# Score products of two attention stages, issued for two units at a time

**Profiler page.** How to read it: one execution, slowest core, us unless ns; L and a number is a source line. 1 busy time by engine, 2 the same in 40 slices (tenths; PEclk the granted TensorE clock), 3 DMA queues, 4 the chain that set the end, 5 groups by cost and what they waited for, 6 DMA issues and landing times.

```text
span 1757.9 us, 21690 instructions
## 1 busy us (share of the span) xinstructions
PE 1652.6 (94%) x7491; PEld 1313.7 (75%) x7511; DVE 886.5 (50%) x1111; ACT 792.5 (45%) x870; POOL 943.9 (54%) x431
## 2 busy tenths in 40 slices
PE   7889997899999989999998999999999999999997
PEld 5666775677777758887876688877888787768886
DVE  4543355777777753335377433354333654343333
ACT  4522333577766644433543444344444433244433
POOL 4235432699899945554625455545555440145553
PEclk9985997999999989999999999999999995799999
DMA  9430442599999955555530665555655550045550
GB/s 326 148 110 10 132 136 84 190 339 344 305 344 333 343 170 177 186 191 167 192 120 5 230 200 187 191 167 177 193 180 191 170 193 21 13 163 173 190 167 24
DMA packets 218845, 315.60 MB, mean 180 GB/s; under 512 B 14352, under 2 KB 170784, under 8 KB 218656
## 3 DMA queue, kind: packets, MB, share of 16 engines
q1 hardware_dynamic: 212832, 301.21, 51.6%
q10 hardware_dynamic: 5952, 13.59, 2.2%
HBM read 313.71 MB, written 1.05 MB: 179 GB/s over the span
## 4 chain that ended last, share of the span: by engine, by line
PE 74%; POOL 11%; issue 6%; DVE 6%; ACT 2%; DMA 0%; POOLq 0%; DVEq 0%; ACTq 0%
PE psum L511 16%; PE psum L513 15%; PE psum L512 15%; POOL sb_w_lo L2103 11%; PE psum L633 4%; PE psum L634 4%; PE psum L635 4%; PE psum L855 3%; PE psum L888 3%; PE psum L871 2%; PE psum L533 2%; PE psum L617 1%; ACT sb_w_hi L1121 1%; PE psum L527 1%; PE psum L859 1%
## 5 line engine op out<-in xcount | busy, mean ns | idle before, releaser
L2103 POOL TENSOR_TENSOR sb_w_lo<-sb_raw,sb_w_hi 128x768 fp32r<-128x768 f32 x284 | 864.1, 3056 | 612.9 <-ACT sb_w_hi L1121 612.9
L1457 DVE TENSOR_TENSOR sb_w_lo<-sb_raw,sb_w_hi 128x1280 fp32r<-128x1280 f32 x284 | 492.3, 1734 | 430.1 <-ACT sb_w_hi L1121 429.9
L1121 ACT ACTIVATE sb_w_hi<-sb_raw 128x2048 fp32r<-128x2048 f32 x284 | 542.1, 1912 | 245.3 <-PE psum L635 113.9
L511 PE MATMUL psum<-sb_w_hi,sb_x_hi 128*128 128x512 f32 x1344 | 540.0, 402 | 18.2 <-DVE sb_x_lo L1479 12.9
L513 PE MATMUL psum<-sb_w_hi,sb_x_lo 128*128 128x512 f32 x1344 | 526.4, 392 | 0.0
L512 PE MATMUL psum<-sb_w_lo,sb_x_hi 128*128 128x512 f32 x1344 | 526.1, 391 | 0.0
L511 PEld LDWEIGHTS psum<-sb_w_hi,sb_x_hi 128*128 128x128 f32 x1344 | 254.3, 189 | 83.7 <-DVE sb_x_lo L1479 17.8
L513 PEld LDWEIGHTS psum<-sb_w_hi,sb_x_lo 128*128 128x128 f32 x1344 | 253.6, 189 | 54.6
L512 PEld LDWEIGHTS psum<-sb_w_lo,sb_x_hi 128*128 128x128 f32 x1344 | 254.4, 189 | 50.0
L633 PE MATMUL psum<-sb_w_hi,sb_h_hi 128*128 128x512 f32 x352 | 137.3, 390 | 6.0 <-DVE sb_h_lo L1665 6.0
L634 PE MATMUL psum<-sb_w_lo,sb_h_hi 128*128 128x512 f32 x352 | 137.0, 389 | 0.0
(11 more groups left out here) (268 smaller groups left out, 1525.2 us busy)
## 6 DMA issues: line engine op xcount, KB each, us to landing
sb_raw<-ffn_wg SPq DMA_DIRECT2D x88, 512.0 KB, 4.0
sb_raw<-ffn_wu SPq DMA_DIRECT2D x88, 512.0 KB, 5.0
sb_raw<-ffn_wd SPq DMA_DIRECT2D x88, 512.0 KB, 4.1
sb_raw<-w_expert_gate SPq DMA_DIRECT2D x64, 512.0 KB, 3.8
sb_raw<-w_expert_up SPq DMA_DIRECT2D x64, 512.0 KB, 4.9
sb_raw<-w_expert_down SPq DMA_DIRECT2D x64, 512.0 KB, 4.3
sb_raw<-w_in SPq DMA_DIRECT2D x24, 512.0 KB, 10.7
sb_raw<-diff_w_in SPq DMA_DIRECT2D x24, 512.0 KB, 4.6
```

The source lines that it names most:

```text
L511: pe.matmul(bank, xh, wh, start=first, stop=False)
L1121: act.activation(w_hi[:, n % SPLIT, :], raw[:, n % RAW, :], ACT.Copy).then_inc(hi_done, 1)
L1457: dve.tensor_tensor(w_lo[:, n % SPLIT, 0:LO_V], raw[:, n % RAW, 0:LO_V], w_hi[:, n % SPLIT, 0:LO_V].bitcast(F32), ALU.subtract).then_inc(l ...
L2103: pool.tensor_tensor(w_lo[:, n % SPLIT, LO_V:CHUNK], raw[:, n % RAW, LO_V:CHUNK], w_hi[:, n % SPLIT, LO_V:CHUNK].bitcast(F32), ALU.subtrac ...
```

**Starting point.**

- Median of the timed runs: 1765.49 us (1764.17 to 1767.41, 3 runs)
- Profiled execution, first to last instruction (span): 1757.9 us
- Median of the timed runs less that span: 7.6 us
- PE busy in the span: 1652.6 us (94%)
- DVE, ACT, POOL busy: 886.5, 792.5, 943.9 us
- Mean granted clock of PE, as a share of 2.4 GHz: 0.948
- Differential stage, first score product to the first product after the stage: 905.66 to 949.97 us
- Neighbourhood stage, the same: 1453.46 to 1522.05 us

**Computes.**

```python
# differential attention: 8 heads, two score maps of 64 dimensions per head
sc = jnp.einsum('bqhcd,bshcd->bhcqs', qb, k).astype(jnp.float32) * scale
p = jax.nn.softmax(sc, axis=-1)
a = (p[:, :, 0] - lam * p[:, :, 1]).astype(v.dtype)
return jnp.einsum('bhqs,bshe->bqhe', a, v)          # values of 128 dimensions

# neighbourhood attention: 16 heads of 64 dimensions, a bias and a window per row
sc = jnp.einsum('bqhd,brqjhd->bhqrj', q_row, k_win).astype(jnp.float32) * scale
sc = sc + bias.astype(jnp.float32)[None]
p = jax.nn.softmax(sc.reshape(b, nh, GRID_W, kh * kw), axis=-1)
return jnp.einsum('bhqrj,brqjhd->bqhd', p, v_win)   # values of 64 dimensions
```

**Change tried.** Scores of two units in one call.

For the two stages named "diff" and "na" the function `score_pair(n)` takes the place of `score(n)` and `score(n + 1)`. It issues the first map of both units and then the second map of both, so that neighbouring products use different halves of the rows and different PSUM banks. It is called ahead of the loop for units 0 and 1 and then at every even `n` for units `n + 2` and `n + 3`. The two other attentions of the program keep `score`.

```diff
--- before.py
+++ after.py
@@ -860,6 +860,20 @@
                                              start=False, stop=True)
                     last.then_inc(scores, 1)
 
+                def score_pair(n):
+
+                    if n >= 4:
+                        pe.wait_ge(probs_done, u0 + n - 2)
+                    for j in range(2):
+                        for half in range(2):
+                            i, p = units[n + half]
+                            m = score_map(name, p, j)
+                            last = pe.matmul(psum[:, (u0 + n + half) % 4, j * S:j * S + S],
+                                             rows_of(qT, m, slice(i * P, i * P + P)),
+                                             rows_of(kT, m, slice(0, S)), start=True, stop=True)
+                            if j == 1:
+                                last.then_inc(scores, 1)
+
                 def turn_probs(n):
                     i, p = units[n]
                     u = u0 + n
@@ -896,11 +910,18 @@
                 pe.wait_ge(k_out, QKT0[name] + QKT_BANKS[name])
                 pe.wait_ge(proj_out0, PROJ_AT[last_proj] + 1)
                 pe.wait_ge(proj_out1, PROJ_AT[last_proj] + 1)
-                score(0)
-                score(1)
+                paired = name in ("diff", "na")
+                if paired:
+                    score_pair(0)
+                else:
+                    score(0)
+                    score(1)
                 for n in range(len(units)):
                     if n + 2 < len(units):
-                        score(n + 2)
+                        if not paired:
+                            score(n + 2)
+                        elif n % 2 == 0:
+                            score_pair(n + 2)
                     turn_probs(n)
                     if n >= 1:
                         apply(n - 1)
```

**Effect.** Faster: a run takes 1.8% less time than it did.

| | before | after |
|---|---|---|
| Median of the timed runs | 1764.83 us (1763.66 to 1767.41, 4 runs) | 1733.49 us (1731.15 to 1735.96, 4 runs) |
| Profiled execution, span | 1757.9 us | 1731.6 us |
| Mean granted clock, share of 2.4 GHz | 0.948 | 0.959 |
| Differential stage, as in the table above | 44.3 us | 40.3 us (905.56 to 945.90) |
| Neighbourhood stage | 68.6 us | 44.5 us (1449.74 to 1494.28) |

The ratio of the times is 0.9822, with a 95% interval of 0.9808 to 0.9836. The forecast was 1731 us; the time lies 2.5 us above it and inside its own range. Not all of its terms came out, as the last sections show.

The account below looks back on a forecast made before the run. PE was taken to set the pace, DVE close behind; gains of 2.6 (differential) and 31.6 us (neighbourhood) off the 1757.9 us span gave 1723.7, plus 7.6 to the median: 1731 us, own range 1725 to 1739.

Parts of the forecast that it names:

- The overlap in the loop: Both stages' loops: score products in the two row halves run at once, a pair taking 1.11 us instead of 2.12.
- The rival without overlap: Loop products run one after another, a pair of scores stays at 2.12 us, time near 1765 us; chance 0.05.
- The wait of the pair: Paired scores wait for exponentials of unit n - 1, already awaited by earlier transposes on PE; adds nothing.
- DVE as the bound of the differential stage: Differential stage: DVE needs 4.71 us per pair against PE's 4.07, so DVE sets the pace; gain 2.6 us.
- Seven pairs by 0.37: Differential stage: units 2 to 15 make seven pairs, each saving 0.37 us, together 2.6 us.
- the odd piece: Differential stage: DVE's single 1.69 us piece at 939.96 in the chain, assumed unchanged.
- The rival of a fall to 1.2 GHz here: Differential stage: PE's new idle time drops the clock, 7.74 us per pair, time near 1773 us; chance 0.06.
- The level of the second stage: Neighbourhood stage: mostly 2.4 GHz with pairs, net gain 31.6 us of 68.6; chance 0.64.
- a charge of 1.5 us for a short fall: Neighbourhood stage: allowance for a short clock fall, between nothing and one pair at the low level, 3.3 us.
- the sum at full clock: Neighbourhood stage at 2.4 GHz throughout: its pieces add up to 35.5 us, a gain of 33.1.
- The rival of the low level throughout: Neighbourhood stage stays at 1.2 GHz for all or most, gain 11.4 us there, 1739 to 1753 us; chance 0.25.
- The distance of 7.6 us around the span: Whole kernel: the timed median stands 7.6 us above the profiled span, carried over unchanged to reach 1731 us.

Follow-up runs that it names:

- experiment 6: The kernel of experiment 3 with DVE's copies of odd units' turned probabilities in the differential stage given to ACT; 1723.55 us.
- experiment 3: The kernel after, with five zero products ahead of the neighbourhood stage's first transposes and two ahead of the second; 1729.51 us.
- experiment 7: The kernel of experiment 6 plus five and three zero products ahead of the neighbourhood stage's products with the values of units 13 and 15; 1718.5 us.
- experiments 1 and 4: The kernel after with paired scores issued unit by unit, 1734.83 us; the kernel after with the differential stage unpaired, 1735.51 us.
- experiment 2: The kernel before, single scores, with five zero products in the neighbourhood stage's first wait for exponentials; 1733.55 us.
- experiment 5: The kernel before, with the neighbourhood stage's score products over 128 rows instead of 64, so output differs; 1731.3 us in one run.

**Why the prediction came out, and where it did not.**

**The overlap in the loop: right.** A pair of scores was priced at 1.11 us and takes 1.06 to 1.16 at full clock, 2.01 at the low level where four records took 2.00. The rival without overlap fell. The wait of the pair added nothing that a bracket shows.

**DVE as the bound of the differential stage: right in kind, low in size.** The period was put at 4.71 us and is 4.67, and experiment 6 shows the cause by taking a copy away. The gain was put at 2.6 us and is 4.0. "Seven pairs by 0.37" was not how it came (units 2 and 3 have their scores at the head, so the loop has six pairs of scores, as the forecast counts them for the other stage): five pairs gained 5.08 - 4.67 = 0.41 each, 2.0 together; the stage's head, up to the DVE maxima at 916.50 before and 915.81 after, gave 10.84 - 10.25 = 0.6; the odd piece "left as it is" shrank from 1.69 to 0.51, 1.2 less; and the last 0.2 came at the stage's end. In both kernels this piece ends with the operation that POOL was at when it began (last section), and the paired stage meets POOL at another one; the times show this in every trace, but no run changed POOL's work. The rival of a fall to 1.2 GHz here did not occur: PEclk is 1.00 over the whole stage.

**The level of the second stage: the direction right, one term far too small.** The forecast took the higher level as the likelier, with a charge of 1.5 us for a short fall, at most one pair's 3.3. The fall lasted 20.5 us, close to three pairs. Its price is the 8.1 us by which experiment 3 is shorter. This is the step that failed: the gain of the stage was put at 31.6 and is 24.1, and of the 7.5 missing the charge explains 8.1 - 1.5 = 6.6 and the sum at full clock (35.5 against 36.4 in experiment 3) another 0.9. That sum itself held: experiment 7, without either fall, takes 35.1, so the 0.9 is best put down to the second fall below. The reason given for the short fall, that no half-height product stands alone any more, was not shown either; experiments 1 and 4 give the same 20.5 us with other orders and other places in time, and experiment 2 shows single half-height products at the full level from start to end. What they do to a level that has fallen is shown only by contrast: 61 us low with single scores in a fully busy PE, 20.5 with pairs, in three traces out of three. A stage that the change leaves alone fits the first half of this: in the attention of the first block, whose loop holds single products of 64 and of 8 rows (lines 855 and 859), the kernel after has PE busy in 41.00 of 41.00 us at a PEclk of 0.50 (130 to 171 us). There the level came back about 5.7 us behind the last of these products, but in the trace of experiment 3 about 11.5 us behind it, so their end alone does not set the moment. Why it comes back with pairs, and after just that length, stays open; so does whether the full-height products of experiment 5 would bring it back, as it never fell there.

The rival of the low level throughout drew on the Trainium skill, TensorE: Matmul & The Clock Gate, Part 4: transposes do not count as PE-busy in the same way. Here a stage of 64 transposes ran at 2.4 GHz to its end in experiments 2 and 5 (PEclk 1.00 over 35.70 and 35.10 us), so the transposes alone did not decide the level. Nor did they keep it from rising: in the trace of experiment 3 it rose within a run of 16 transposes (line 830) that were PE's only work from 128.22 us on, behind 1.39 us without any (PEclk 0.50 from 129 to 130 us, 1.00 from 131 to 132). For these transposes the measurement speaks against the rule.

**The stage's end: not seen.** The second low stretch of 6.8 us, behind a wait of 1.14 us for DVE's copy, stood in no step. In the profile the work behind the stage took 1.5 us more than before, and zero products in the wait removed the stretch in experiment 7.

**The distance of 7.6 us around the span: wrong, and it hid the miss.** The forecast added the distance between the median and the profiled span as if it were constant. The profiled execution of the kernel after took 1733.44 us by its own time for a span of 1731.6, so what lies around a span is 1.8 us. The other executions of the kernel before have spans of 1754.7 to 1763.8, with the same 1.8 around them: the profiled one, at 1757.9, was merely among the quicker. With 1.8 the sum would have been 1725.5, which is 8 us too fast; the 5.8 us too much in this term covered most of the 6.6 too little in the clock's charge. The total was near the mark because two errors cancelled. The same spread makes the change look larger by the medians (31.3 us) than by the two profiles (26.3).

**What to carry to other kernels.**

When the same instructions take twice as long in one stage as in another, look at the granted clock first, and then at the wait where it fell: filling that one wait with 1.25 us of products of zeros was worth as much (1733.55 us) as the whole reordering (1733.49). A step that speeds PE beside an engine that is nearly as busy is worth the difference of the two periods (0.41 us of 1.01 here), so price the second engine before the first, and move its work too (the stage 4.7 us shorter in experiment 6). Compare a sum that is made on one profiled execution with that execution's own time, and don't carry its distance to a median of others as if it lay around the span.

**What the hardware showed that I had not expected.**

- A fallen clock can stay down under full load: 61.4 us at 1.2 GHz with PE busy in all of it and single half-height scores in the loop. With pairs the level came back after 20.5 us in the traces of all three kernels in which it fell at the first wait.
- Putting products of 64 rows between products of 128 has a price. A unit takes 2.48 us with half-height scores and 2.20 with full-height ones at the same clock. The Trainium skill says in TensorEngine Tiling (Array Packing), section Key Properties, that changing the tiling mode drains the engine; the trace agrees, with about 0.28 us per unit, though no run separates a drain from other costs of the change. Pairs halve the number of changes: in the kernel after the second transposes of a pair take 0.44 us (1475.49) where those right behind scores take 0.59 (912.16).
- DVE's small piece in the differential stage, 128x2 numbers, takes 0.23 us most of the time, but once 1.69 in the kernel before and once 0.51 in the kernel after. It ends with the operation that POOL had under way: before at 939.96 + 1.69 = 941.65 us, where POOL's ends at 939.72 + 1.90 = 941.62; after at 932.59 + 0.51 = 933.10, where POOL's ends at 931.80 + 1.27 = 933.07. In experiment 6 it is held twice, for 1.04 and 2.07 us, and in all nine traces the end of such a long piece lies within 0.04 us of the end of a POOL operation. So the length of this piece moves with the timing of the stage against POOL.
